# Forgetting attention over more chunks, with reductions by halving and one PSUM bank per pair of heads

### What does this kernel compute?

```python
proj = x @ w_in      # columns: qa ka va fa | qb kb vb rb a1 | ga gb
# A: forgetting attention, 8 heads x 64
s = einsum('bqhd,bkhd->bhqk', q, k) * 64**-0.5 + cq[..., :, None] - ck[..., None, :]
s = where(k_pos <= q_pos, s, -inf)
oA = einsum('bhqk,bkhd->bqhd', softmax(s), v)
# B: gated linear attention, 4 heads, dk 128, dv 256, in blocks of 64 frames
oB = (rms_norm(gla(qb, kb, vb, decay)) * g_gla) * silu(rb)
merged = sigmoid(ga) * (oA @ w_a_out) + sigmoid(gb) * (oB @ w_b_out)
x1 = LN(alpha * x + merged @ w_o)     # then a ConvFFN, a per-layer embedding and two more norms
```

### Which lines change?

The chunks of qb move behind those of qa and become the first four of the slots between which the attention's steps are hung. Steps are given as (FS, FM, FB and FX, FP) slots: (0, 3, 4, 6), (6, 8, 9, 11), (11, 13, 14, 16), (16, 18, 19, 21), where slots 0 to 3 are qb, 4 to 11 G, 12 to 19 vb and 20 to 27 rb. Before, they were FS, FM, FB, FX, FP at 0 to 4, 4 to 8, 8 to 12 and 12 to 16, with slots 0 to 7 G, 8 to 15 vb and 16 to 23 rb. All other steps move by four slots, so they keep their chunk. Maxima and sums over the eight tiles are three tensor-tensor operations of 520, 260 and 130 columns in place of one reduction with a permuted operand. The values and denominators of both heads of a pair go to one bank, one head in partitions 0 to 63 and one in 64 to 127, and one reciprocal and one multiplication serve both.

```diff
-NKB, NK, NV, NQB, NQA = 0, 4, 8, 12, 16
+NKB, NK, NV, NQA, NQB = 0, 4, 8, 12, 16
-        for h in range(H_B):
-            chunk("own", NQB + h, "qb", h)
-            if h == 0:
-                step("VT", 3)
-            for n in range(2 * h, min(2 * h + 2, NPT)):
-                step("KT", n)
-            if h == 3:
-                step("decO")
         for j in range(4):
             chunk("own", NQA + j, "qa", j)
+            if j == 0:
+                step("VT", 3)
+            for n in range(2 * j, min(2 * j + 2, NPT)):
+                step("KT", n)
+            if j == 3:
+                step("decO")
...
-        FOX_AT = [0, 4, 8, 12]
-        for slot in range(40):
-            for d, name in ((4, "FP"), (3, "FX"), (2, "FB"), (1, "FM"), (0, "FS")):
+        FOX_AT = [(0, 3, 4, 6), (6, 8, 9, 11), (11, 13, 14, 16), (16, 18, 19, 21)]
+        for slot in range(44):
+            for d, names in ((3, ("FP",)), (2, ("FB", "FX")), (1, ("FM",)), (0, ("FS",))):
...
-        for kind, n0 in (("G", NG), ("vb", NVB), ("rb", NRB), ("ga", NGA), ("gb", NGB)):
-            for j in range(8):
+        for kind, n0, count in (("qb", NQB, 4), ("G", NG, 8), ("vb", NVB, 8), ("rb", NRB, 8), ("ga", NGA, 8), ("gb", NGB, 8)):
+            for j in range(count):
...
                 pe.wait_ge(s_sum, 2 * j + 2)
-                o = [take(pe, "FP", 2 * j + a) for a in range(2)]
+                o = take(pe, "FP", j)
                 for t in range(KT):
                     for a in range(2):
                         h, r = 2 * j + a, slice(a * DH, (a + 1) * DH)
-                        mm(o[a][r, 0:QF], v[:, t, h * DH:(h + 1) * DH], sc[:, h % 3, t, :], start=(t == 0), stop=(t == KT - 1))
+                        mm(o[r, 0:QF], v[:, t, h * DH:(h + 1) * DH], sc[:, h % 3, t, :], start=(t == 0), stop=(t == KT - 1))
...
+            halved = [0]
+
+            def over_tiles(out, s, op):
+
+                t = half[:, halved[0] % 2]
+                halved[0] += 1
+                link(dve.tensor_tensor(t, s[:, 0:4, :], s[:, 4:8, :], op))
+                link(dve.tensor_tensor(t[:, 0:2, :], t[:, 0:2, :], t[:, 2:4, :], op))
+                return dve.tensor_tensor(out, t[:, 0, :], t[:, 1, :], op)
...
-                dve.tensor_reduce(mx[:, h % 2, :], s.rearrange("p t q -> p q t"), AX.X, ALU.max).then_inc(s_mx, 1)
+                over_tiles(mx[:, h % 2, :], s, ALU.max).then_inc(s_mx, 1)
...
-                dve.tensor_reduce(sums[:, h % 2, :], sc[:, h % 3].rearrange("p t q -> p q t"), AX.X, ALU.add).then_inc(s_sum, 1)
-
-            def fox_out(h):
-                j, r = h // 2, h % 2 * DH
-                o = product(dve, "FP", h)[r:r + DH]
-                link(dve.reciprocal(rc[r:r + DH, :], o[:, QF:2 * QF]))
-                dve.tensor_tensor(oO[r:r + DH, j, DEC_T:W], o[:, 0:QF], rc[r:r + DH, :], ALU.mult).then_inc(drained("FP", h), 1)
+                over_tiles(sums[:, h % 2, :], sc[:, h % 3], ALU.add).then_inc(s_sum, 1)
+
+            def fox_out(j):
+                o = product(dve, "FP", j)
+                link(dve.reciprocal(rc, o[:, QF:2 * QF]))
+                dve.tensor_tensor(oO[:, j, DEC_T:W], o[:, 0:QF], rc, ALU.mult).then_inc(drained("FP", j), 1)
```

More of the change, by code:

```diff
@@ L247, in build @@
         ksM, ksS, ksH = at("ksM", H_B, P), at("ksS", H_B, P), at("ksH", H_B, P)
-        S_lo, S_f, rc = at("S_lo", H_B, DV), at("S_f", H_B, DV), at("rc", QF)
+        S_lo, S_f, rc, half = at("S_lo", H_B, DV), at("S_f", H_B, DV), at("rc", QF), at("S_lo", 2, 4, QF)
         AT, ASH = at("AT", H_B, P), at("ASH", H_B, SH)
@@ L315, in build @@
         PLAN = []
-        SPLIT = [n for n in range(NVB) if n < NQB or n >= NG]
+        SPLIT = [n for n in range(NVB) if n < NQA or n >= NG]
         def chunk(name, n, *args):
@@ L383, in build @@
-        extra_at(3, "glaP")
-        extra_at(7, "glaQ")
-        extra_at(8, "sampin")
-        for l in range(7):
[L387 to L393, removed]
-        for d, name in ((0, "SS"), (1, "SX"), (3, "ST"), (6, "SP")):
-            extra_at(19 + d, name)
@@ new lines, in build @@
+        for slot in range(44):
+            for d, names in ((3, ("FP",)), (2, ("FB", "FX")), (1, ("FM",)), (0, ("FS",))):
+                for pair in range(4):
+                    if FOX_AT[pair][d] == slot:
+                        for name in names:
+                            if name in ("FS", "FP"):
+                                extra_at(slot, name, pair)
+                            else:
+                                extra_at(slot, name, 2 * pair)
+                                extra_at(slot, name, 2 * pair + 1)
@@ new lines, in build @@
+        extra_at(7, "glaP")
+        extra_at(11, "glaQ")
+        extra_at(12, "sampin")
+        for l in range(7):
+            extra_at(20 + 2 * l - (l == 0), "lvA", l)
+            extra_at(21 + 2 * l, "lvB", l)
+            extra_at(22 + 2 * l, "lvC", l)
+        extra_at(35, "lvC", 7)
+        extra_at(20, "A0")
+        extra[20].insert(0, extra[20].pop())
+        extra_at(18, "SQ")
+        for d, name in ((0, "SS"), (1, "SX"), (3, "ST"), (6, "SP")):
+            extra_at(23 + d, name)
@@ L409, in build @@
+        extra_at(23, "vT", 0)
+        extra_at(24, "vT", 1)
+        extra_at(25, "vTs")
+        extra_at(27, "ksT")
+        extra_at(31, "Shalo")
+        for h in range(H_B):
+            extra_at(36 + h, "O", h)
+        extra_at(41, "rms")
+        extra_at(31, "act", "rb")
+        extra_at(35, "act", "ga")
+        extra_at(40, "ogate")
+        extra_at(42, "oscale")
+        extra_at(43, "act", "gb")
         slot = 0
-        for kind, n0 in (("G", NG), ("vb", NVB), ("rb", NRB), ("ga", NGA), ("gb", NGB)):
-            for j in range(8):
+        for kind, n0, count in (("qb", NQB, 4), ("G", NG, 8), ("vb", NVB, 8), ("rb", NRB, 8), ("ga", NGA, 8), ("gb", NGB, 8)):
+            for j in range(count):
@@ L634, in own @@
                 o = take(pe, kind, j)
-                if n == NQB:
+                if n == NQA:
                     pe.wait_ge(s_xoi, 16)
@@ L695, in fox_values @@
                         h, r = 2 * j + a, slice(a * DH, (a + 1) * DH)
-                        mm(o[a][r, 0:QF], v[:, t, h * DH:(h + 1) * DH], sc[:, h % 3, t, :], start=(t == 0), stop=(t == KT - 1))
+                        mm(o[r, 0:QF], v[:, t, h * DH:(h + 1) * DH], sc[:, h % 3, t, :], start=(t == 0), stop=(t == KT - 1))
                 for a in range(2):
                     r = slice(a * DH, (a + 1) * DH)
-                    mm(o[a][r, QF:2 * QF], ones[:, 0:DH], sums[:, a, :], start=True, stop=True).then_inc(filled("FP", 2 * j + a), 1)
+                    ins = mm(o[r, QF:2 * QF], ones[:, 0:DH], sums[:, a, :], start=True, stop=True)
+                ins.then_inc(filled("FP", j), 1)
             def sample_scores():
@@ L812, in ao @@
                     read(pe, "SP")
-                    for h in range(H_A):
-                        read(pe, "FP", h)
+                    for i in range(4):
+                        read(pe, "FP", i)
                 o = take(pe, "ao", j)
@@ L1102, in gla_out @@
                 if h == 0:
-                    read(act, "FP", H_A - 1)
+                    read(act, "FP", 3)
                 copy(obT[:, 2 * h:2 * h + 2, :], o)
@@ L1188, in _ @@
                         if h >= 3:
-                            product(act, "FP", h - 3)
+                            product(act, "FP", (h - 3) // 2)
                         for g in range(2):
@@ L1629, in _ @@
                 elif s == "FP":
-                    fox_out(2 * a[0])
-                    fox_out(2 * a[0] + 1)
+                    fox_out(*a)
                 elif s == "SS":
@@ L1857 @@
     order = []
-    for o, n in ((O_KB, 512), (O_K, 512), (O_V, 512), (O_QB, 512), (O_Q, 512), (O_VB, 1024), (O_RB, 1024), (O_GA, 1024), (O_GB, 1024)):
+    for o, n in ((O_KB, 512), (O_K, 512), (O_V, 512), (O_Q, 512), (O_QB, 512), (O_VB, 1024), (O_RB, 1024), (O_GA, 1024), (O_GB, 1024)):
         order.append(blocks(w[:, o:o + n]))
```

### Where does the old version spend its time?

One profiled execution on the slowest core, in us unless ns is written; L12 is line 12 of the kernel. 1 busy time (PEld: TensorE's weight loads), 2 busy tenths in 40 slices (PEclk: granted clock), 3 DMA queues, 4 the chain that ended last, 5 costly groups with the idle time before them and its releaser, 6 DMA issues.

```text
span 587.4 us, 10045 instructions; the slowest of 8 cores (581.0 to 587.4 us)
## 1 busy us (share of the span) xinstructions
PE 554.7 (94%) x4113; PEld 529.8 (90%) x4113; DVE 261.3 (44%) x581; ACT 196.0 (33%) x392; POOL 48.3 (8%) x140
## 2 busy tenths in 40 slices
PE   1989999999999999988999999999998999999994
PEld 0779999999999787888999999999998999999993
DVE  1544454100004667577554422521686666610256
ACT  3448878112226553333223432300510000000265
POOL 0000000000000210000000000001042333300001
PEclk9989999999999999999899899999999999999998
DMA  8941112111115332353355343788578877787851
GB/s 210 301 159 37 37 36 63 46 37 36 69 50 178 108 99 73 119 174 108 109 179 180 109 144 110 232 262 259 187 258 283 269 260 264 264 272 257 252 176 41
DMA packets 28028, 92.64 MB, mean 158 GB/s; under 512 B 2872, under 2 KB 6856, under 8 KB 27856
## 3 DMA queue, kind: packets, MB, share of 16 engines
q1 hardware_dynamic: 27984, 92.01, 48.1%
HBM read 89.66 MB, written 2.34 MB: 157 GB/s over the span
## 4 chain that ended last, share of the span: by engine, by line
PE 83%; DVE 7%; DMA 4%; SPq 3%; issue 1%; ACT 1%; DVEq 0%; ACTq 0%
PE ps L546 37%; PE ps L533 9%; PE ps L535 9%; PE ps L534 9%; PE ps L895 7%; DMA sb<-wts 4%; DVE sb L1331 2%; SPq L1792 2%; PE ps L659 2%; PE ps L696 1%; PE ps L738 1%; DVE sb L1254 1%; DVE sb L1353 1%; PE ps L779 1%; PE ps L797 1%
## 5 line engine op out<-in xcount | busy, mean ns | idle before, releaser
L546 PE MATMUL ps<-sb 128*128 128x146 f32 (+1 forms) x1824 | 238.7, 290 | 1.7 <-DMA sb<-wts 1.7
L546 PEld LDWEIGHTS ps<-sb 128*128 128x128 f32 x1824 | 232.9, 191 | 3.4 <-DMA sb<-wts 1.9
L1006 ACT ACTIVATE sb<-ps 128x146 f32<-128x146 f32 (+5 forms) x135 | 47.7, 384 | 160.7 <-PE ps L535 88.9
L533 PE MATMUL ps<-xp_hi_r,ring_hi_r 128*128 128x348 f32 (+1 forms) x288 | 95.2, 331 | 0.3 <-ACT sb L1044 0.3
L534 PE MATMUL ps<-xp_lo_r,ring_hi_r 128*128 128x348 f32 (+1 forms) x288 | 93.9, 326 | 0.0
L535 PE MATMUL ps<-xp_hi_r,ring_lo_r 128*128 128x348 f32 (+1 forms) x288 | 93.9, 326 | 0.0
L1254 DVE SCALAR_TENSOR_TENSOR sb<-sb 128x146 f32<-128x146 f32 (+2 forms) x178 | 59.8, 389 | 33.4 <-ACT sb L1012 30.4
L533 PEld LDWEIGHTS ps<-xp_hi_r,ring_hi_r 128*128 128x128 f32 x288 | 55.3, 192 | 5.2 <-issue 3.7
L534 PEld LDWEIGHTS ps<-xp_lo_r,ring_hi_r 128*128 128x128 f32 x288 | 55.5, 193 | 0.0
L535 PEld LDWEIGHTS ps<-xp_hi_r,ring_lo_r 128*128 128x128 f32 x288 | 55.3, 192 | 0.0
L895 PE MATMUL ps<-sb 128*128 128x146 f32 x352 | 44.0, 287 | 0.0
(11 more groups left out here) (179 smaller groups left out, 560.1 us busy)
## 6 DMA issues: line engine op xcount, KB each, us to landing
sb<-wts SPq DMA_DIRECT2D x148, 512.0 KB, 4.6
sb<-xnat SPq DMA_DIRECT2D x8, 448.0 KB, 4.1
x_raw_raw<-xall SPq DMA_DIRECT2D x4, 696.0 KB, 13.7
sb<-params SPq DMA_DIRECT2D x1, 1597.5 KB, 20.1
x_raw_raw<-xall SPq DMA_DIRECT2D x2, 692.0 KB, 16.3
sb<-xown SPq DMA_DIRECT2D x1, 584.0 KB, 16.8
o_y<-sb SPq DMA_DIRECT2D x4, 146.0 KB
sb<-ck SPq DMA_DIRECT2D x1, 512.0 KB, 6.6
```

Source lines behind the costliest of these rows:

```text
L533: mm(out, w, x, start=first, stop=False)
L546: ins = mm(out, w[:, k0 + k, :], x[:, k, :], start=(k == 0), stop=(k == nk - 1))
L1006: return act.activation(out, in_, ACT.Copy, scale=scale)
```

### How fast was the old version?

| what | us |
|---|---|
| time, median of 3 | 590.62 |
| lowest of 3 | 590.38 |
| profiled execution, span | 587.4 |
| TensorE matmul busy | 554.7 (94%) |
| VectorE busy | 261.3 (44%) |
| ScalarE busy | 196.0 (33%) |
| GpSimd busy | 48.3 (8%) |

### What happened to the run time?

The kernel now needs 1.1% less time.

The changed kernel takes 583.89 us (median; 582.83 to 584.43) against 590.5 us before (the kernel before, measured beside it). The ratio is 0.989, 95% interval 0.986 to 0.992: 6.6 us faster.

A forecast was written before the change was run, and what follows sets the result against it. The prediction took TensorE to bound the stretch, with only its waits to give back: -5.4 us (maxima) + 0.7 (last pair's sums) + 0.5 (first pair) = -4.2 us, so 586.4 us, range 584.0 to 590.0.

The forecast's parts named there:

- TensorE bounds the stretch and only its waits can be given back: Between 150 and 345 us TensorE waited 6.5 us in all; at most that, 1.1%, can come out.
- The maxima: TensorE's four waits of up to 2.0 us, where transposes need VectorE's reduction, were all to vanish: -5.4 us.
- The first pair's chunks: Four qb chunks of 2.16 us, crowded with other VectorE and ScalarE work, were allowed 0.5 us of new waiting.
- The last pair's sums: Before the last pair's values, 2.0 us less cover against halvings 1.3 us faster: wait from 1.1 to about 1.8 us, +0.7.
- The reciprocals behind the path: On VectorE, four whole reciprocals instead of eight half ones save 4 x 0.97 us, counting only where a wait shortens.
- The size of the halving: On VectorE, three halvings take about 1.4 us against 2.06 to 2.08 us per reduction; sixteen save about 10 us.

### Why the prediction got the direction and missed the size

**The main cause.** TensorE sets the time of the attention's stretch (from the first transposes of the decayed keys to the first output product of the linear attention, 172 us of the span), and it waited there for VectorE's maxima and sums. The change takes 3.8 us of waiting off TensorE (the stretch without its clock losses goes from 167.8 to 164.0 us), and 2.7 us more because TensorE is at half clock for less time there (3.8 us lost before, 1.1 us after, mean of the cores). That makes the 6.6 us between 590.5 and 583.9 us. The part that carries it is the halving: with halving alone the kernel took 582.8 us, with everything but the halving 588.4 us.

**TensorE bounds the stretch and only its waits can be given back: right for the waits, wrong as a ceiling.** The forecast put 6.5 us as the most that could come out, the sum of the waits. 3.8 us of the waits came out, close to the 4.2 us of the forecast's sum, and yet 6.6 us were gained. Of the waits of 2.0 us for the third and fourth pair's maxima, ten of sixteen (three and seven of the eight cores) were followed by some 3.4 us at a granted clock of 0.50, which cost 1.7 us more each time. With these same waits filled with products that nobody reads the kernel took 586.8 instead of 589.9 us and all ten pieces at half clock were gone, while the stretch without clock losses stayed at 167.9 us. This missing term, -2.7 us, is the step that failed: the forecast priced a wait at its own length. 2.1 us of it are the ten pieces, which the filled waits account for; 0.6 us are other pieces, mostly those behind the small products of 128x32 at about 319 us, on eight cores before and on four after. Why four fewer, no run here settles. The page's clock digits, 9 in nearly every slice of 14.7 us, hide these pieces; the clock by windows of 2 us shows them. The Trainium skill, "TensorE: Matmul & The Clock Gate", "Part 1: The HAM clock gate", says that the throttled state is the default and that activity releases it. By that rule a removed wait can pay twice; the trace agrees for these two places, where ten of sixteen waits of 2.0 us were followed by half clock and none of the filled ones. A wait's length alone doesn't foretell it: with the spreading alone a wait of 2.2 us ahead of the last pair's values was followed by half clock on no core, and two shorter ones in a row, 1.3 and 0.8 us, on four.

**The maxima: three of four right.** All four waits (5.4 us) were to go because two or three chunks now lie between scores and transposes. The last three went. But the first pair's became 0.9 us instead of 0.4. Its cover had grown, from 5.0 us (one G chunk) to 6.1 us (three qb chunks), but VectorE took up the scores 2.2 us after TensorE had finished them, because it first computed the own decay, where before it began at once (core 0 of the changed kernel; TensorE's scores ended at 186.75 us):

```profile
187.62 1.38 DVE L1318 TENSOR_TENSOR_SCAN sb<-sb 128x584 f32<-128x584 f32 x1
188.91 0.33 DVE L1334 TENSOR_SCALAR sb<-ps,sb 128x130 f32<-128x130 f32 x1
189.63 1.36 DVE L1326 TENSOR_TENSOR sb<-sb 128x520 f32<-128x520 f32 x1
189.15 1.91 POOL L1711 TENSOR_TENSOR sb<-sb 128x64 f32<-128x64 f32 x3 [188.70 <-DVE sb L1318]
```

Part of that 0.9 us is a collision: the first halving took 1.36 us, alone 0.70, while GpSimd computed three operations of 128x64. And the reason was half wrong, since with the order of before and both other parts TensorE waited only 0.7 us for maxima. Spreading alone gave 587.6 us against 589.9: it took 5.0 us of waits for maxima away and brought 4.2 us of others. Undone from the whole change it left the time at 583.8 us, and the stretch without clock losses even 1.3 us shorter.

**The first pair's chunks: mis-sized.** 0.5 us of new waiting were allowed; 0.5 us at the maxima and 0.8 us at the first G chunk's split weights came, 1.3 us. The splitting stood behind the late halvings in VectorE's queue.

**The last pair's sums: mis-sized the other way.** The wait was to grow from 1.1 to 1.8 us and stayed at 1.1. From spreading to values there were 7.4 us before and 5.7 us after (280.22 to 287.66 and 281.93 to 287.68 us on core 0). The halvings give 1.2 us of that, and 0.6 us is the sample's query copies, which stood between shift and sums before and now stand ahead of the shift. This miss of 0.7 us and the one of 0.8 us ahead of it nearly cancel, so that the sum for the waits (4.2 us forecast, 3.8 measured) came out closer than its terms.

**The reciprocals behind the path: wrong.** The forecast named the saving, 4 x 0.97 us, and gave it no weight, as VectorE doesn't bound the stretch. With one bank, one reciprocal and one multiplication per pair as the only change the kernel took 585.1 us, ratio 0.992. VectorE divides one pair right before it takes up the next pair's scores, so 0.6 us came off each of three waits for maxima (1.0, 2.0, 2.0 to 0.35, 1.4, 1.4 us), and behind these shorter waits there was no half clock on any core. In the whole change the spreading had already freed these waits, so it could show only at the last pair: there the spreading alone had a new wait of 1.3 us behind the last division, and with the one reciprocal it was gone.

**The size of the halving: nearly right.** 1.4 us were estimated and 1.46 measured, against 2.06. The gains of the three parts don't add up: halving, one bank and spreading gave 7.1, 4.8 and 2.3 us alone (from the medians), 14.2 us, and together they gave 6.6, because all three act on the same three waits, and the pieces at half clock behind these can go only once.

### What carries over to other kernels?

Before giving a wait of TensorE a price, look at the granted clock in the windows right behind it: here two waits of 2.0 us cost 1.7 us more each on some cores, and with 0.6 us less waiting that was gone. Which waits do so has to be read from the trace of all cores, as a wait of 2.2 us elsewhere cost nothing more on any core. Where several parts of a change act on the same wait, price them together and ask which alone would do: the cheapest way was less work on VectorE ahead of the maxima, and moving the steps apart mostly moved the waits to other chunks. Instructions that look off the path count if they stand in the queue ahead of one that is on it.

### What did the runs show of the hardware?

- VectorE's halvings, which have two SBUF inputs, were held up by GpSimd: those of 520 and 260 columns took 1.96 and 1.56 us instead of 0.69 and 0.43, beside two GpSimd multiplications of 128x584 (1.45 and 1.91 us). Each ended about its own undisturbed time after the end of the multiplication that it met (215.08 us against 214.52 + 0.69, and 216.68 against 216.38 + 0.43), as if it had been stopped and not slowed. In the kernel before, the reductions, with one input, overlapped the same multiplications and took 4.13 us for two, against 3.98 to 4.09 at the other pairs. The Trainium skill, "GPSIMD Engine Reference", section 1, lists the SBUF interfaces as shared with VectorE, with contention for instructions with two SBUF inputs. The traces agree. So a halving, faster alone, can be slower than the reduction that it replaces if it meets GpSimd: 3.52 + 0.29 = 3.8 us against 2.06.
- A piece at half clock lasted about 3.4 us in this stretch, on a few cores of the experiments twice that, and cost 1.7 or 3.4 us, so that the stretch's lengths on the cores are steps: 169.5, 171.3 and 172.9 us before, 164.0 and 165.7 us after (core 0 165.6).
- A reciprocal of 130 columns from PSUM takes 0.97 us on 64 and on 128 partitions.
